# Moving fillers to GpSimd's queue, low-rank outputs ahead of the level steps, and modulation turns in groups of four, in a two-layer hybrid transformer kernel

### What is the reference?

```python
for l in range(DEPTH):
    mx = jnp.split(jax.nn.silu(c) @ w_mod[l] + b_mod[l], 6, axis=-1)
    mc = jnp.split(jax.nn.silu(c_ctx) @ w_mod[l] + b_mod[l], 6, axis=-1)
    hx = modulate(rmsnorm(zx, norm1_g[l]), mx[0][:, None], mx[1][:, None])
    hc = modulate(rmsnorm(zc, norm1_g[l]), mc[0], mc[1])
    yc, yx = token_mixer(hc, hx, ang, ..., not last)
    zx = zx + mx[2][:, None] * yx
    hx = modulate(rmsnorm(zx, norm2_g[l]), mx[3][:, None], mx[4][:, None])
    ...
    f = moe_ffn(...)            # 16 experts, top 2, rows gathered by expert
    zx = zx + mx[5][:, None] * fx
return rmsnorm(zx, final_g)

def token_mixer(...):
    qx, ix, ffx, fbx, gx, dqx, dkvx, gax, gbx = split_in(hx @ w_in)
    ...
    oxf, oxb = hgrn2_direction(..., False), hgrn2_direction(..., True)
    a_x = hgrn2_readout(oxf + oxb, gx, hg_norm_g)
    q_x, k_x, v_x = mla_qkv(dqx, dkvx, q_norm_g, kv_norm_g, w_uq, w_ukv, ang)
    m_x = from_heads(blocked_attend(q_x, concat(k_c, k_x), concat(v_c, v_x)))
    y_x = merge_branches(a_x, m_x, gax, gbx, w_pa, w_pb, w_o)

def mla_qkv(dq, dkv, ...):      # dq: 384 columns; dkv: 256 + 32 rope columns
    q = rmsnorm(dq, q_norm_g) @ w_uq
    kv = rmsnorm(dkv[..., :256], kv_norm_g) @ w_ukv
    k_pe = rope_2d(dkv[..., 256:])   # rope on the latent tokens
```

### What was edited?

Only the load of q in layer 0 still has fillers behind it, two on SyncE's queue; the other four are sent from GpSimd's queue after it has copied the rope rows of the keys (`kpe_in`), ahead of the subtractions for the late gates. The two kpe outputs become one of 64 rows over all tokens, from a stationary that holds both the swapped and the plain columns. Of the six low-rank outputs, two (layer 0) or three (layer 1) are computed whole ahead of the level steps, the others in pairs in listed steps. Four modulation units add into one PSUM bank, each in its own pair of rows, by a stationary read at a shifted column; rows are copied, turned and biased once for each group of four. `take_gates(0)` goes ahead of the eight additions that restore H.

```diff
@@ -55,13 +55,18 @@
-LOW_RANK = [("dq", 0), ("dq", 1), ("dq", 2), ("ckv", 0), ("ckv", 1), ("kpe", 0), ("kpe", 1)]
+LOW_RANK = [("dq", 0), ("dq", 1), ("dq", 2), ("ckv", 0), ("ckv", 1), ("kpe", 0)]
+AHEAD = (2, 3)
+LOW_RANK_STEPS = ([*range(0, 24, 2), 24, 25, 26, 27], [n for n in range(18) if n % 3 != 1])
...
 MODS_IN = (MODS[4:16], MODS[16:])
-ROWS_BANKS, TURNED_BANKS, TURNED_BANK = (6, 7), (5, 3, 4, 0), 5
+ROWS_BANKS, TURNED_BANK = (6, 7), 5
+GROUP = 4
 LOW_RANK_BANKS = (5, 6)
@@ -71,7 +76,7 @@
-FILL_BEHIND = (("q", 0), ("g", 0), ("dkv", 0))
+FILL_BEHIND = (("q", 0),)
 LATE_UNITS = ("ga0", "gb0", "ga1", "gb1", "o0", "o1")
@@ -125,6 +130,30 @@
+def group_done(l, n):
+    u = mod_place(l).get(n)
+    m = MODS.index(MODS_IN[l][u]) if u is not None else 0
+    return m // GROUP if m % GROUP == GROUP - 1 else None
+def low_rank_at(l, n):
+    if n not in LOW_RANK_STEPS[l]:
+        return None
+    e = LOW_RANK_STEPS[l].index(n)
+    return AHEAD[l] + e // 4, e % 4 * 2
+def low_rank_taken(l, n):
+    here = low_rank_at(l, n - 2)
+    return here[0] if here and here[1] == 6 and here[0] < 5 else None
 def psum_plan():
@@ -136,10 +165,12 @@
         for unit in some:
-            m = MODS.index(unit)
-            fixed[("mod", *unit)], fixed[("modT", *unit)] = ROWS_BANKS[m % 2], TURNED_BANKS[m] if m < 4 else TURNED_BANK
-            turns.extend([(("mod", *unit), "g", "mod_rows", m + 1), (("modT", *unit), "g", "mod_added", m + 1)])
+            fixed[("mod", *unit)] = ROWS_BANKS[0]
+            turns.append((("mod", *unit), "g", "mod_rows", 1))
+        fixed[("modT", 0)] = TURNED_BANK
+        turns.append((("modT", 0), "g", "mod_added", 1))
@@ -150,23 +181,30 @@
         start = len(turns)
-        freed = [("dq_raw", 1), ("dq_raw", 2), ("dq_raw", 3), ("ckv_raw", 1), ("ckv_raw", 2), ("kpe_mul", 1), ("kpe_mul", 2)]
+        freed = [("dq_raw", 1), ("dq_raw", 2), ("dq_raw", 3), ("ckv_raw", 1), ("ckv_raw", 2), ("kpe_mul", 2)]
+        def low_rank(i):
+            turn = (LOW_RANK[i][0], l, LOW_RANK[i][1])
+            fixed[turn] = LOW_RANK_BANKS[i % 2]
+            return [(turn, l, *freed[i])]
+        for i in range(AHEAD[l]):
+            turns += low_rank(i)
         turns += [(("diag", l, 0), l, "diag_in", 1)]
...
             turns += [(("lev", l, n), l, "att_in", n + 1)]
-            if n % 4 == 0:
-                turn = (LOW_RANK[n // 4][0], l, LOW_RANK[n // 4][1])
-                fixed[turn] = LOW_RANK_BANKS[n // 4 % 2]
-                turns += [(turn, l, *freed[n // 4])]
+            if low_rank_at(l, n) and low_rank_at(l, n)[1] == 0:
+                turns += low_rank(low_rank_at(l, n)[0])
             place = mod_place(l)
-            if n - 2 in place:
-                u = MODS_IN[l][place[n - 2]]
-                turns += [(("modT", *u), "g", "mod_added", MODS.index(u) + 1)]
+            group = group_done(l, n - 2)
+            if group:
+                turns += [(("modT", group), "g", "mod_added", group + 1)]
             if n in place:
...
                 fixed[("mod", *u)] = ROWS_BANKS[1]
-                turns += [(("mod", *u), "g", "mod_rows", MODS.index(u) + 1)]
+                turns += [(("mod", *u), "g", "mod_rows", MODS.index(u) // GROUP + 1)]
             if j == 3 and h:
@@ -301,9 +339,10 @@
         rope = sb("rope_sb", [P, 2, T])
-        vrows = sb("vrows", [P, 2, P])
-        silu_wide = vrows[:, :, :].rearrange("p a b -> p (a b)").rearrange("p (k c) -> p k c", c=32)
+        silu_pad = sb("silu_pad", [P, 6 + KD * 32])
+        silu_wide = silu_pad[:, 6:].rearrange("p (k c) -> p k c", c=32)
         fold = sb("fold", [P, 32])
@@ -339,10 +378,12 @@
         uq_pad = sb("uq_pad", [P, NOPE + 3 * MH * ROPE])
-        kpe_pad = sb("kpe_pad", [P, NOPE + KD * ROPE])
+        kpe_both = sb("kpe_both", [P, KD, 2 * ROPE])
         uq_sw = uq_pad[:, NOPE:].rearrange("p (k h c) -> p k h c", k=3, h=MH)
-        kpe_sw = kpe_pad[:, NOPE:].rearrange("p (k c) -> p k c", k=KD)
         arena, arena_r = twice("arena", [P, 6 * 2048 + 1024])
+        vrows = arena[:, 0:2 * P].rearrange("p (a b) -> p a b", a=2)
@@ -502,7 +539,7 @@
                         fills = [(slots_in, 0), *((slots_out, r) for r in range(1, ROUNDS_OF_SLOTS))]
-                        for rows, r in fills[2 * place:2 * place + 2]:
+                        for rows, r in fills[2 * place:2 + 4 * place]:
                             sp.dma_start(rows.rearrange("(e r p) d -> r p e d", r=ROUNDS_OF_SLOTS, p=CAP)[r],
@@ -604,34 +641,36 @@
-            sc = silu_wide
             def mod_product(unit, k):
...
                 u = ("mod", *unit)
+                i = MODS.index(unit) % GROUP
                 if k == 0:
...
                         pe.wait_ge(*at("silu_c", "g", 1))
-                    claim(u)
+                    if i == 0:
+                        claim(u)
                     landed(u)
                 g = slice(k % 4 * 32, k % 4 * 32 + 32)
-                x = mm(banks[g, bank[u], :], sc[:, k, :], slot(u, CH)[:, k, :], start=(k < 4), stop=(k >= 4))
+                c = 6 + k * 32 - 2 * i
+                x = mm(banks[g, bank[u], :], silu_pad[:, c:c + 32], slot(u, CH)[:, k, :],
+                       start=(i == 0 and k < 4), stop=(i == GROUP - 1 and k >= 4))
                 if k == KD - 1:
...
-            def mod_turn(unit):
-                o = claim(("modT", *unit))
-                pe.wait_ge(*at("mod_rows", "g", MODS.index(unit) + 1))
+            def mod_turn(group):
+                o = claim(("modT", group))
+                pe.wait_ge(*at("mod_rows", "g", group + 1))
                 for i in range(4):
-                    x = mm(o[:, 2 * i:2 * i + 2], mod_rows(unit)[:, i * P:(i + 1) * P], fold[:, 0:2], start=True, stop=True)
-                full(x, ("modT", *unit))
+                    x = mm(o[:, 8 * i:8 * i + 8], RS[:, i * P:(i + 1) * P], fold[:, 0:8], start=True, stop=True)
+                full(x, ("modT", group))
...
                 place = mod_place(l)
-                if n - 2 in place:
-                    mod_turn(MODS_IN[l][place[n - 2]])
+                if group_done(l, n - 2):
+                    mod_turn(group_done(l, n - 2))
                 if n in place:
@@ -662,13 +701,10 @@
                     products(1)
-                    mod_turn(MODS_EARLY[0])
             full(x, ("ssq1", 0))
             products(2)
-            mod_turn(MODS_EARLY[1])
             products(3)
-            mod_turn(MODS_EARLY[2])
-            mod_turn(MODS_EARLY[3])
+            mod_turn(0)
@@ -757,29 +793,27 @@
-                def low_rank(n):
-                    name, i = LOW_RANK[n // 4]
+                def low_rank(r, tiles_k):
+                    name, i = LOW_RANK[r]
                     turn = (name, l, i)
-                    if n % 4 == 0:
+                    if tiles_k[0] == 0:
                         claim(turn)
                         landed((("dq" if name == "dq" else "dkv"), l))
-                        if turn == ("kpe", l, 1):
+                        if name == "kpe":
                             pe.wait_ge(*at("kpe_sw", l, 1))
                     o = banks[:, bank[turn], :]
-                    for k in range(n % 4 * 2, n % 4 * 2 + 2):
+                    for k in tiles_k:
                         pe.wait_ge(*at("h_back", l, k + 1))
...
                             x = mm(o[:, every], slot(("dkv", l), KVR + ROPE)[:, k, i * P:(i + 1) * P], H[:, k, every], **at_ends)
-                        elif i == 0:
-                            x = mm(o[0:QK, every], slot(("dkv", l), KVR + ROPE)[:, k, KVR - NOPE:KVR + ROPE], H[:, k, every], **at_ends)
                         else:
-                            x = mm(o[0:QK, NCTX:T], kpe_pad[:, k * ROPE:k * ROPE + QK], H[:, k, NCTX:T], **at_ends)
-                    if n % 4 == 3:
+                            x = mm(o[0:2 * ROPE, every], kpe_both[:, k, :], H[:, k, every], **at_ends)
+                    if tiles_k[-1] == KD - 1:
                         full(x, turn)
@@ -829,6 +863,8 @@
+                for i in range(AHEAD[l]):
+                    low_rank(i, range(KD))
                 pe.wait_ge(*at("q_ready", l, HEADS))
@@ -839,7 +875,9 @@
                     full(x, ("lev", l, n))
-                    low_rank(n)
+                    if low_rank_at(l, n):
+                        r, k = low_rank_at(l, n)
+                        low_rank(r, (k, k + 1))
                     mod_at(l, n)
@@ -1165,13 +1203,12 @@
-            def take_mod(unit):
-                m = MODS.index(unit)
-                o = read(act, ("mod", *unit))
-                if m >= (2 if unit in MODS_EARLY else 1):
-                    read(act, ("modT", *MODS[m - 2 if unit in MODS_EARLY else m - 1]))
-                fn(mod_rows(unit), o, ACT.Copy).then_inc(S("mod_rows"), 1)
+            def take_mod(group):
+                o = read(act, ("mod", *MODS[GROUP * group + GROUP - 1]))
+                if group:
+                    read(act, ("modT", group - 1))
```

(86 more changed lines are left out.)

### What did one profiled run look like?

The page is one execution under the profiler, slowest core; times in us unless marked ns, Lnnn a source line. Parts: engine busy times, 40 slices in busy tenths (PEclk is TensorE's granted clock), DMA queues, the critical chain, the costliest instruction groups (busy, mean ns, idle before and its releaser), DMA issues.

```text
span 1850.8 us, 21021 instructions
## 1 busy us (share of the span) xinstructions
PE 1593.4 (86%) x7492; PEld 1129.7 (61%) x7492; DVE 1057.4 (57%) x1705; ACT 838.7 (45%) x1273; POOL 138.6 (7%) x118
## 2 busy tenths in 40 slices
PE   6995389788999994999999589788999949999994
PEld 3884155535766662677777368555588836777773
DVE  4205177637603324899998420765541149999982
ACT  3412144325502324777877362343230147778772
POOL 0430000002000002000000144001000010000000
PEclk9998699989999996999999699899999979999996
DMA  9988655331002424899999512343402558999962
GB/s 367 299 280 288 214 195 192 107 142 47 1 1 91 182 96 188 308 390 388 402 386 371 195 46 73 124 159 130 170 1 91 227 199 319 400 388 397 394 254 77
DMA packets 92495, 396.88 MB, mean 214 GB/s; under 512 B 5452, under 2 KB 10374, under 8 KB 80134
## 3 DMA queue, kind: packets, MB, share of 16 engines
q1 hardware_dynamic: 85088, 370.63, 54.1%
q10 hardware_dynamic: 3878, 12.68, 2.1%
q0 software_dynamic: 3456, 12.58, 1.8%
HBM read 338.20 MB, written 57.67 MB: 214 GB/s over the span
## 4 chain that ended last, share of the span: by engine, by line
PE 77%; DVE 9%; DMA 8%; issue 3%; ACT 2%; POOL 1%; ACTq 0%; POOLq 0%; DVEq 0%; SPq 0%
PE banks L690 14%; PE banks L682 10%; PE banks L1053 6%; PE banks L1054 6%; PE banks L1055 6%; DMA W<-in_w_mod 4%; PE banks L1084 3%; PE banks L1085 3%; PE banks L1086 3%; PE banks L840 2%; DMA W<-in_w_in 2%; PE banks L917 2%; PE banks L644 2%; PE banks L777 2%; PE banks L618 1%
## 5 line engine op out<-in xcount | busy, mean ns | idle before, releaser
L1053 PE MATMUL banks<-W_r,arena_r 128*96 128x512 f32 x384 | 155.9, 406 | 3.4 <-ACT arena_r L1415 3.4
L2005 DVE TENSOR_TENSOR W_r<-W,H_r 128x1024 fp32r<-128x1024 f32 x128 | 148.2, 1220 | 2.5 <-DVE nbi L1995 1.7
L1405 ACT ACTIVATE H_r<-W 128x1024 fp32r<-128x1024 f32 x128 | 124.9, 1054 | 0.0
L1891 DVE TENSOR_TENSOR arena<-banks,arena 128x512 f32<-128x512 f32 (+1 forms) x32 | 17.8, 558 | 170.3 <-ACT arena L1358 170.3
L1358 ACT ACTIVATE arena<-banks 128x512 f32<-128x512 f32 (+1 forms) x32 | 15.7, 491 | 194.4 <-PE banks L690 113.1
L1054 PE MATMUL banks<-H_r,arena_r 128*96 128x512 f32 x256 | 103.3, 403 | 0.0
L1055 PE MATMUL banks<-H_r,arena_r 128*96 128x512 f32 x256 | 103.0, 402 | 0.0
L1085 PE MATMUL banks<-arena_r,OL_r 128*96 128x512 f32 x256 | 101.0, 394 | 0.0
L1054 PE MATMUL banks<-OL_r,arena_r 128*96 128x512 f32 x256 | 100.9, 394 | 0.0
L1086 PE MATMUL banks<-arena_r,OL_r 128*96 128x512 f32 x256 | 100.5, 393 | 0.0
L1055 PE MATMUL banks<-OL_r,arena_r 128*96 128x512 f32 x256 | 100.4, 392 | 0.0
(11 more groups left out here) (331 smaller groups left out, 3857.5 us busy)
## 6 DMA issues: line engine op xcount, KB each, us to landing
W<-in_w_gate_e SPq DMA_DIRECT2D x32, 2048.0 KB, 13.0
W<-in_w_mod SPq DMA_DIRECT2D x24, 2048.0 KB, 8.1
W<-in_w_in SPq DMA_DIRECT2D x18, 2048.0 KB, 9.7
W<-in_w_up_e SPq DMA_DIRECT2D x16, 2048.0 KB, 12.5
W<-in_w_down_e SPq DMA_DIRECT2D x16, 2048.0 KB, 11.9
VG<-in_w_up_e SPq DMA_DIRECT2D x16, 2048.0 KB, 12.9
arena<-in_w_down_e SPq DMA_DIRECT2D x16, 2048.0 KB, 11.3
slots_out<-rope_sb SPq DMA_DIRECT2D x5, 6144.0 KB, 46.8
```

The lines of the kernel that those rows point to most:

```text
L1053: mm(o, xsT_hi[p][:, k, :], lo[:, k, :], start=(k == 0), stop=False)
L1405: fn(w_hi[name][:, c], w_raw[name][p][:, c], ACT.Copy).then_inc(S("w_hi", l), 1)
L2005: vv.tensor_tensor(w_lo[name][p][:, w], w_raw[name][p][:, w], w_hi[name][:, w].bitcast(F32), ALU.subtract) \
```

### How fast was the old version?

| | |
|---|---|
| median of 3 runs | 1,856.69 us (1,854.06 to 1,858.41) |
| the profiled execution | 1,852.94 us, span 1,850.8 us |
| TensorE matmul busy | 1,593.4 us, 86% |
| VectorE, ScalarE, GpSimd busy | 1,057.4, 838.7, 138.6 us |
| chain that ended last | PE 77%, DVE 9%, DMA 8%, issue 3%, ACT 2%, POOL 1% |
| moved by DMA | 396.88 MB, mean 214 GB/s |
| a filler into slots_out | 6144.0 KB, 46.8 us from issue to landing (median of 5) |

### What was predicted before the run?

Layer 0's steps were taken as bound by the first unit's stall, then by unit transfers and VectorE; layer 1's by busy TensorE. Gains 38 + 14 + 12 - 2 = 62 us gave 1,794 us, range 1,770 to 1,820.

### Did it help?

New time over old: 0.9675, so faster.

| | before | after |
|---|---|---|
| median | 1,857.55 us (1,854.06 to 1,864.56, 4 runs) | 1,796.78 us (1,793.14 to 1,805.43, 4 runs) |
| the profiled execution | 1,852.94 us, span 1,850.8 us | 1,800.02 us, span 1,797.9 us |
| TensorE matmul busy | 1,593.4 us | 1,581.0 us |
| VectorE, ScalarE, GpSimd busy | 1,057.4, 838.7, 138.6 us | 1,054.4, 829.1, 141.5 us |

The ratio of after to before is 0.9675, 95% interval 0.9627 to 0.9723: 3.25% faster, 61 us by the medians. The two profiled executions lie 52.9 us apart; what the trace is asked to explain is that 52.9 us, the rest is spread between runs.

What follows compares the result with a forecast made beforehand.

Steps and rivals of the forecast that it cites:

- One term of 14 us: Layer 0's level steps: about 25 us less TensorE work, 14 us counted, since transfer and VectorE bound the steps next.
- removes some 38 us: Layer 0's level steps: with two fillers ahead, the first modulation unit lands before the first step, removing some 38 us.
- some 122 us for twelve units: Rest of layer 0's steps: one unit per two steps, 8.05 us transfer and about 2 us product, some 122 us.
- a free gap: Ahead of layer 0's level steps: two low-rank outputs move into the gap there, part of about 25 us less TensorE work.
- Layer 1: 12 us: Layer 1's level steps, TensorE busy 52.33 of 60 us: three outputs fill the gap, one and six turns go, 12 us.
- 10 us of TensorE's work on the three outputs: Ahead of layer 1's steps: three outputs of 256 columns, some 3.4 us each, fill the gap.
- the 2 us charged: GpSimd's queue in layer 0: four fillers, estimated 93 us, delay the gates' subtractions; idle time nearly covers it, 2 us lost.
- The strongest way to the other side: GpSimd held until four fillers drain, 187 us, some 100 covered; levels gain only the stall: 1,903 us; slower given 0.05.

### Why was the prediction right, and which of its terms were not?

**The total.** Forecast were 1,794 us and a gain of 62 us. Measured were 1,796.78 us, ratio 0.9675 [0.9627, 0.9723], 61 us by the medians and 52.9 us between the two profiled executions. The sum was 38 + 14 + 12 - 2 us. By stages of the traces it was 37.7 + 2.0 + 12.9 us, 1.8 us at the start of the program and a loss of 1.5 us in stretches that the change does not touch. One term of 14 us missed nearly whole. That the total still lay within 3 us is luck: the medians differ by 8 us more than the traces account for, which is within the spread of runs.

**The main cause: a weight load behind four fillers on one queue.** Before, SyncE's queue sent four fillers of 6 MB ahead of the first modulation unit of layer 0's level steps. That unit was sent at 171.4 us, its product waited for its weights until 215.3 us, and from 182 to 215 us TensorE and ScalarE did nothing and VectorE 0.11 us, with the DMA engines 78% busy. With the fillers parted the unit was sent at 131.5 us, and its product ran at 175.8 us. The stretch up to that product fell from 174.1 to 136.4 us. With the fillers parted alone on the kernel before, the time was 1,814.02 against 1,852.71 us, and layer 0 from its first projection to its first query product took 303.5 us, the same as with the whole change (303.4 us), against 343.1 us before. With the fillers put back into the changed kernel the product waited until 211.1 us. The step "removes some 38 us" was right in size and in cause.

**The step that failed: 14 us from less TensorE work in layer 0's steps.** The prediction held that the transfer of one modulation unit after another through one slot of SBUF, 8.05 us, and its product, about 2 us, would pace the steps, and that the kernel before was much slower than that because of TensorE's work. It wrote some 122 us for twelve units, and 121.9 us were measured from the first unit's product to the last, but the agreement is chance: that stretch holds eleven intervals. At the prediction's own 10.05 us they would have taken 111 us, about 15 us less than the 125.8 us before. They came 11.1 us apart, after 11.4 us before, and the stretch gave 3.9 us. So the limit was right in kind and mis-sized: transfers on the chain took 7.65 to 9.09 us, and four of the twelve products took 3.35 to 3.64 us and not about 2. With half the transfer for each unit, TensorE doing the same number of products, the stretch fell from 121.9 to 104.6 us and the total from 1,796.78 to 1,785.96 us (on different chips, with ratios to before of 0.9675 and 0.9633): the transfers held the steps for those 17.3 us. The 3.9 us are not all that could be won: with no low-rank output ahead of the steps the stretch was 119.4 us.

**Where TensorE's saved time went.** In that stretch its matmuls were busy for 111.79 of 125.8 us before and 95.73 of 121.9 us after: 16 us less busy, 3.9 us less time. It turned into waits for weights (12.2 us in seven waits; before, 3.9 us in two behind the long one) and a lower clock: the granted clock fell from 0.98 to 0.87. These rows of the changed kernel are a unit's product behind a short wait, the stretch just ahead of the next unit's product, without a matmul, and that product itself (columns: PE, PEld, DVE, ACT and POOL busy, then clock, DMA share, GB/s):

```profile
230.74:232.66 1.92, 1.92 (x17) 0.48 (x18) 1.92 (x3) 0.65 (x2) 0.00 (x0) 1.00 0.00 0
237.40:241.80 4.40, 0.00 (x0) 0.00 (x0) 4.33 (x8) 1.24 (x3) 0.00 (x0) 0.80 0.59 225
241.86:245.50 3.64, 3.64 (x17) 0.66 (x17) 0.69 (x1) 0.37 (x1) 0.00 (x0) 0.50 0.00 0
```

TensorE did nothing for 4.4 us, the clock fell on the way, and the product ran at 0.50, the level of 1.2 GHz, for 3.64 us; the one before it, at 1.00, the level of 2.4 GHz, took 1.92 us. The Trainium skill, "TensorE: Matmul & The Clock Gate", Part 1 on the HAM clock gate, says that the gate knows only these two rates and takes the lower one for an idle array; these rows agree, with 1.00 in one product and 0.50 in the next, behind 4.4 us without a matmul.

**Two pieces of the change seem to work against it in layer 0.** Two low-rank outputs are computed ahead of the steps, meant by the prediction to fill a free gap. They put the first level product, the first matmul of the steps, from 170.3 to 172.2 us, though the stage before it ended 1.1 us sooner. And the last low-rank output, kpe, runs in pairs of products in steps 24 to 27, behind the last unit, where no transfer hides its pairs of 1.9 us and more. With no output ahead and all pairs done by step 23, the stretch behind the last unit was 36.6 us in place of 45.1, and with only the pairs drawn forward it was 36.5 us; in the six kernels with pairs in steps 24 to 27 it was 41.0 to 45.1 us, so this part is shown. In the second of these kernels the stretches before it grew by 2.6 and 2.1 us. With no output ahead the granted clock among the units was 0.99 in place of 0.87 and the stretch 2.5 us shorter, which is no more than the spread between profiles. The totals do not part the three kernels (ratios to before 0.9682 with none ahead and 0.9641 with only the pairs forward, against 0.9675). Of the 14 us forecast, 3.9 came among the units and 1.9 were lost behind them: 2.0 us.

**Layer 1: 12 us, near in size, wrong in its parts.** Measured were 12.9 us. The prediction put 10 us of TensorE's work on the three outputs that fill the gap ahead of the steps. Without any ahead layer 1 took 214.9 us against 215.5, so they gave nothing that shows: with them the first level product came 3.7 us later and the steps ran 3.1 us shorter. With the modulation units turned one by one again layer 1 took 225.9 us and the whole kernel 1,809.08 us. So 10.4 us go with the turns in fours, nearly twice the 5.7 us of TensorE time that six turns take. Two things moved with them: VectorE, which takes each turn in its own order, waited for turned rows 16.7 us in seven waits before and 6.0 us in two after, and the granted clock in these steps was 0.85 with the turns one by one against 0.95 with the change (0.93 before). Which of the two gave how much is not shown, but a lower clock alone is not enough: without any edit to the turns these steps took 105.2 us at 0.96 and 109.8 us at 0.88, and 117.8 us at 0.85 with the turns one by one. The agreement of 12 and 12.9 us is thus in part luck.

**The fillers on GpSimd's queue: the estimate was wrong, and the 2 us charged do not show.** The prediction scaled the 1.94 us of a scatter of 128 rows to 93 us for four fillers and charged 2 us. Four fillers took GpSimd 4.16 us. The DMA engines were 79% busy during attention in place of 10%, and attention took 64.60 us in both. The strongest way to the other side, GpSimd held until the fillers had drained, did not occur: they landed 33.2 to 112.8 us after they were sent, and GpSimd had finished with them after 4.16 us. (By its own terms, 1,857 - 38 + 87 us, that other side comes to 1,906 us and not 1,903.)

**What stays open.** How the 10.4 us of the turns divide between VectorE's waits and the clock; what gave the other 2.5 us of layer 1; and whether a kernel with no output ahead is really faster, since its profiled stages say so and its median does not. Single stages that no edit reached differ by up to 3.5 us between profiles, and the profiled execution can lie 8.6 us from the median: with the fillers put back the medians give 26.7 us gained over before where the profiles give 18.3.

### What carries over to other kernels?

A queue that sends in order turns bulk traffic without a deadline into a stall of whatever load stands behind it; look in the queue's timeline for the load that a stage waits for, and move the bulk to a stage and a queue where the DMA engines are idle. Before pricing work taken from an engine, measure the interval that the next limit allows, and count intervals and not units: here 16 us less of TensorE's busy time gave 3.9 us, as the units came 11.1 us apart and not 10.05. Filler work belongs where a transfer hides it. Small results that another engine takes in its own order can be worth batching for more than their own time: here 10.4 us for 5.7.

### What did the runs show of the hardware that was not expected?

A direct transfer of 6 MB cost GpSimd 969 to 1,230 ns, about half of the 1.94 us that one indirect scatter of 128 rows of 4 KB cost it and about as much as the 0.96 us of others of the same kind, though it has twelve times the rows:

```profile
L1578 POOL DMA_DIRECT2D slots_out<-rope_sb x4: 969/988/1230, 337.3 to 340.5; - x4
...
DMA to landing us min/median/max: 33.2/66.8/112.8
```

The Trainium skill, "Perfetto Trace Analysis", section "DMA Instruction — SWDGE (GPSIMD)", says that the end of such an instruction in a profile is when its descriptors have been made, not when the data have moved. The rows agree: about 1 us for the instruction, 33.2 us at least to landing.

TensorE's lower clock came with less work between waits: with 575 matmuls by the records among the units and 12.2 us of waits for weights the granted clock was 0.87 over 121.9 us, with 619 matmuls and 7.8 us of waits it was 0.99 over 119.4 us. With 571 matmuls and 0.4 us of such waits, when the transfers were halved, it was 0.95 over 104.6 us. The 44 more matmuls cost no time in these profiles.
